# A feed-forward opening that starts two products of the second pair early, and a reordered ending

### Which function is being tuned?

```python
x = x + rms_norm(mix_out, norm_mix_post[l])
h = rms_norm(x, norm_ffn_pre[l])
gate = causal_dwconv(jnp.einsum("btd,df->btf", h, ffn_w_gate[l]), ffn_conv_w[l], ffn_conv_b[l])
up = jnp.einsum("btd,df->btf", h, ffn_w_up[l])
ffn_out = jnp.einsum("btf,fd->btd", jax.nn.gelu(gate, approximate=True) * up, ffn_w_down[l])
x = x + rms_norm(ffn_out, norm_ffn_post[l])
```

### What was edited?

`early` products are G1 and G2 of pair 1 in step 0. Their weight blocks are loaded into spare space of two large tiles. The opening order becomes G1, G2 of pair 0, G1, G2 of pair 1, and then G5, G3, G6, G7, G4 of pair 0; the operands of `h` are turned in that order too, so the one made for G5 (a difference of left halves) comes third. The sums in rows that make these operands, the weight sums, the copies and the splits of VectorE and ScalarE are reordered to match. At the ending the four remainders of the second weight group are computed before the two joins instead of between them, the join of the fourth row tile comes ahead of the third tile's evictions, and the middle one of the last three stores is issued by ScalarE's queue.

```diff
 LO1, LO2, LO6 = range(40, 43)
 
 
-OPENING = [(0, q) for q in (G1, G2, G3, G7, G5, G6, G4)]
+OPENING = [(0, G1), (0, G2), (1, G1), (1, G2)] + [(0, q) for q in (G5, G3, G6, G7, G4)]
...
+        early_rows, early_lo = ({q: t[:, 12288 + Q * k:12288 + Q * (k + 1)] for k, q in enumerate((G1, G2))} for t in (h_rows, hl_flat))
...
+        def early(i, x, q):
+            return isinstance(i, int) and (i, x) == (0, 1) and q in (G1, G2)
+
...
+            sp.wait_ge(unit_done, ALL_OUT)
+            for k, q in enumerate((G1, G2)):
+                sp.dma_start(early_rows[q].rearrange("p (j n) -> p j n", j=HALF), w_up_d[:, HALF * k:HALF * (k + 1), 0:P])\
+                    .then_inc(read_back[3], 16)
...
             sp.dma_start(z_gain, row_on_all(norm_ffn_post, 0, D)).then_inc(z_gain_loaded, 16)
             sp.dma_start(x1_last, x1_d).then_inc(read_back[3], 16)
-            for k, (a, b) in enumerate(LAST_COLS):
+            for k in (0, 2):
+                a, b = LAST_COLS[k]
                 sp.wait_ge(fin_done_dve, k + 1)
                 sp.dma_start(out_d[3 * P:, a:b], acc[3][:, a:b]).then_inc(out_stored, 16)
...
@@ -1400,39 +1406,46 @@
             def need(count):
                 pe.wait_ge(h_op_lo, T_OPS + count)
 
-            def first_product(pos, turned_between=()):
-                times_h(0, 0, TURNS[2 * pos], pos, OPENING_BANKS[pos], turned_between)
+            def first_product(pos, between=None):
+                x, q = OPENING[pos]
+                times_h(0, x, q, pos, OPENING_BANKS[pos], between)
+
+            def between(*rows):
+                def turned():
+                    for turn, r in rows:
+                        turn(r)
+                return turned
 
             need(3)
-            first_product(0, (3,))
+            first_product(0, between((less_hi, 3)))
             need(4)
             first_product(1)
-            for r in range(4, 6):
-                turn_pieces(r)
-                less_hi(r)
+            first_product(2)
+            turn_pieces(4)
+            first_product(3, between((less_hi, 4)))
+            turn_pieces(5)
+            less_hi(5)
             turn_pieces(6)
-            turn_pieces(7)
             need(6)
-            first_product(2, (6, 7))
-            turn_pieces(8)
+            product(0, 0, G5, 4, between((less_hi, 6), (turn_pieces, 7)))
+            less_hi(7)
+            need(8)
+            product(0, 0, G3, 5, between((turn_pieces, 8)))
+            less_hi(8)
             turn_pieces(9)
-            need(8)
-            first_product(3, (8, 9))
-            turn_pieces(10)
+            less_hi(9)
             need(10)
-            first_product(4, (10,))
+            product(0, 0, G6, 6, between((turn_pieces, 10)))
+            less_hi(10)
             turn_pieces(11)
-            turn_pieces(12)
             less_hi(11)
+            need(12)
+            product(0, 0, G7, 7, between((turn_pieces, 12)))
             less_hi(12)
-            need(12)
-            pe.wait_ge(product_copied, copied(0, 0, G1))
-            first_product(5)
             turn_pieces(13)
             less_hi(13)
             need(14)
-            pe.wait_ge(product_copied, copied(0, 0, G6))
-            first_product(6)
+            product(0, 0, G4, 8)
             ff_step(0, len(OPENING))
             with pe.Fori(1, LAST) as i:
                 ff_step(i)
...
                     for tile in HALVES[0]:
                         act.wait_ge(tile_stored[tile], tiles_stored(tile) + 16)
-                elif r == 10:
+                elif r == 8:
                     for tile in HALVES[1]:
                         act.wait_ge(tile_stored[tile], tiles_stored(tile) + 16)
+                elif r == 10:
+                    act.wait_ge(op_done, done(0, 1, G2))
...
                     act.wait_ge(*landed(i, source))
                 else:
                     act.wait_ge(weights_summed, summed(i, sum_of(x, q)))
-                act.copy(hi_cells[hi_slot(i, pos)], cell_rows[cell_of(i, source)]).then_inc(op_hi_ready, 1)
+                rows = early_rows[q] if early(i, x, q) else cell_rows[cell_of(i, source)]
+                act.copy(hi_cells[hi_slot(i, pos)], rows).then_inc(op_hi_ready, 1)
...
@@ -1980,38 +1996,38 @@
             x1_square(2)
             pieces_rest(3)
             x1_square(3)
+            hi(0, 2)
             keep_product(0, 0, G1, 4)
-            for r in range(4, 6):
-                pieces_hi(r)
-                if r == 5:
-                    hi(0, 2)
+            hi(0, 3)
+            pieces_hi(4)
+            hi(0, 4)
+            for r in range(4, 7):
                 pieces_rest(r)
-            pieces_hi(6)
-            pieces_hi(7)
-            hi(0, 3)
-            pieces_rest(6)
+                pieces_hi(r + 1)
+            keep_product(0, 0, G5, 6)
+            hi(0, 5)
             pieces_rest(7)
             pieces_hi(8)
+            pieces_rest(8)
             pieces_hi(9)
-            hi(0, 4)
-            pieces_rest(8)
+            hi(0, 6)
             pieces_rest(9)
             pieces_hi(10)
-            hi(0, 5)
-            keep_product(0, 0, G5, 3)
             pieces_rest(10)
             pieces_hi(11)
+            keep_product(0, 0, G6, 4)
+            hi(0, 7)
+            pieces_rest(11)
             pieces_hi(12)
-            pieces_rest(11)
             pieces_rest(12)
-            hi(0, 6)
             pieces_hi(13)
+            hi(0, 8)
             pieces_rest(13)
-            hi(0, 7)
-            keep_product(0, 0, G6, 4)
-            act.wait_ge(halves_added, folded(0, 0, G2))
-            act.copy(ff_x[:, X1, :], ps[:, 5, :]).then_inc(product_copied, 1)
-            hi(0, 8)
+            hi(0, 9)
+            hi(0, 10)
+            first_tap(0, 0, 0)
+            keep_product(0, 0, G4, 4)
+            keep_product(0, 1, G1, 5)
             for k in range(len(OPENING), len(FIRST)):
                 interval(0, k)
             with act.Fori(1, LAST) as i:
@@ -2062,6 +2078,9 @@
             final_scale(2)
             for d in range(1, 4):
                 final_square(3, d)
+            act.wait_ge(fin_done_dve, 2)
+            a, b = LAST_COLS[1]
+            act.dma_start(out_d[3 * P:, a:b], acc[3][:, a:b]).then_inc(out_stored, 16)
 
 
...
@@ -2964,59 +2986,68 @@
             split_lo(*un_out(5, 3))
             mix_ms(2)
             x1_rows(2)
+            weight_sum(0, (0, S1))
             mix_ms(3)
             lo(0, 0)
             x1_rows(3)
             x1_ms(2)
             lo(0, 1)
+
+            def t1_rows(n):
+                dve.wait_ge(xn_left, 2 + n + 1)
+                dve.wait_ge(sq_done, 1 + 2 * TT)
+                dve.tensor_tensor(rows_t1[n], x_rows[:, 2 + n, LEFT], x_rows[:, n, LEFT], ALU.subtract).then_inc(h_summed, 1)
+
+            def t2_rows(n):
+                dve.wait_ge(xn_ready, 2 + TT + 2 + n + 1)
+                dve.wait_ge(h_summed, T_OPS + 1 + n)
+                dve.wait_ge(turned2, 4)
+                dve.tensor_tensor(x_rows[:, n, LEFT], x_rows[:, 2 + n, RIGHT], rows_t1[n], ALU.subtract).then_inc(h_summed, 1)
+
+            def t3_rows(n):
+                dve.wait_ge(xn_ready, 2 + TT + 4)
+                dve.tensor_tensor(rows_t3[:, n, :], x_rows[:, 2 + n, RIGHT], x_rows[:, 2 + n, LEFT], ALU.subtract).then_inc(h_summed, 1)
+
+            def t4_rows(n):
+                dve.wait_ge(h_summed, T_OPS + 3 + n)
+                dve.tensor_tensor(x_rows[:, n, RIGHT], x_rows[:, n, RIGHT], x_rows[:, n, LEFT], ALU.subtract).then_inc(h_summed, 1)
+
+            x1_scale_half(2, LEFT, xn_left)
+            x1_ms(3)
+            lo(0, 2)
+            t1_rows(0)
+            x1_scale_half(3, LEFT, xn_left)
+            t1_rows(1)
+            lo(0, 3)
+            plus_product(0, 0, G2)
             x1_scale_half(2, RIGHT, xn_ready)
-            x1_ms(3)
-            x1_scale_half(2, LEFT, xn_left)
+            weight_sum(0, (0, S2))
+            lo(0, 4)
             x1_scale_half(3, RIGHT, xn_ready)
-            weight_sum(0, (0, S1))
-            x1_scale_half(3, LEFT, xn_left)
-            weight_sum(0, (0, S2))
             weight_sum(0, (0, S4))
-            lo(0, 2)
-            dve.wait_ge(xn_ready, 2 + TT + 4)
-            dve.wait_ge(xn_left, 2 + 2)
-            dve.wait_ge(tile_stored[0], tiles_stored(0) + 16)
+            t2_rows(0)
+            lo(0, 5)
+            t2_rows(1)
+            fold_sum(0, 0, G2, IN_PARTS + 1)
+            weight_sum(0, (0, S3))
+            lo(0, 6)
             for n in range(2):
-                dve.tensor_tensor(rows_t3[:, n, :], x_rows[:, 2 + n, RIGHT], x_rows[:, 2 + n, LEFT], ALU.subtract)\
-                    .then_inc(h_summed, 1)
-            weight_sum(0, (0, S3))
+                t3_rows(n)
+            lo(0, 7)
             for n in range(2):
-                dve.tensor_tensor(rows_t1[:, n, :], x_rows[:, 2 + n, LEFT], x_rows[:, n, LEFT], ALU.subtract).then_inc(h_summed, 1)
-            lo(0, 3)
-            dve.wait_ge(turned2, 4)
```

(143 more changed lines are left out.)

9 lines of the change are left out of this document (3 added, 6 removed).

### Where does the old version spend its time?

One profiled execution on the slowest core, in us unless ns is written; L12 is line 12 of the kernel. 1 busy time (PEld: TensorE's weight loads), 2 busy tenths in 40 slices (PEclk: granted clock), 3 DMA queues, 4 the chain that ended last, 5 costly groups with the idle time before them and its releaser, 6 DMA issues.

```text
span 2702.6 us, 39695 instructions
## 1 busy us (share of the span) xinstructions
PE 2652.7 (98%) x14131; PEld 2262.6 (84%) x14131; DVE 2126.3 (79%) x2430; ACT 1433.8 (53%) x1814; POOL 308.1 (11%) x387
## 2 busy tenths in 40 slices
PE   8999999999999999999979999999999999999997
PEld 6888888888888888888868888888888888888886
DVE  7788888888666554433678898998989989898988
ACT  4365555555643332223555656656666665656663
POOL 1000000000011010000000112212121221212110
PEclk9999999999999999999999999999999999999999
DMA  5344444445534334445635679889897988879785
GB/s 183 116 144 128 144 128 140 132 133 160 202 102 132 90 133 140 140 140 181 208 94 165 205 187 204 174 219 197 195 203 189 204 180 212 196 183 215 181 203 186
DMA packets 473020, 450.62 MB, mean 167 GB/s; under 512 B 15314, under 2 KB 359510, under 8 KB 470632
## 3 DMA queue, kind: packets, MB, share of 16 engines
q1 hardware_dynamic: 417240, 329.30, 39.5%
q0 software_dynamic: 45328, 101.38, 20.6%
q10 hardware_dynamic: 10368, 18.88, 1.8%
HBM read 346.73 MB, written 102.76 MB: 166 GB/s over the span
## 4 chain that ended last, share of the span: by engine, by line
PE 45%; DVE 2%; issue 1%; ACT 1%; DMA 1%; SPq 0%; DVEq 0%; POOL 0%; ACTq 0%; POOLq 0%
PE ps L1322 20%; PE ps L1326 10%; PE ps L1390 5%; PE ps L1389 5%; PE ps L1388 5%; DVE h_rows L3042 0%; DMA h_rows<-down_products 0%; DVE cells L2831 0%; PE ps L1276 0%; DVE cell_parts L2841 0%; DMA down_products<-arena 0%; DVE h_rows L3087 0%; DVE h_rows L3092 0%; DVE arena L2845 0%; ACT cell_parts L1863 0%
## 5 line engine op out<-in xcount | busy, mean ns | idle before, releaser
L1863 ACT CAST cell_parts<-cells 128x1024 fp32r<-128x1024 f32 x325 | 341.9, 1052 | 311.4 <-PE ps L1390 129.5
L2841 DVE TENSOR_TENSOR cell_parts<-cells,cell_parts 128x1024 fp32r<-128x1024 f32 x314 | 383.4, 1221 | 78.8 <-ACT cell_parts L1863 78.8
L1322 PE MATMUL ps<-hl,cell_parts 128*128 128x512 f32 x1408 | 352.4, 392 | 2.8 <-ACT hl L1847 1.6
L2198 POOL DMA_DIRECT2D down_products<-arena x252 | 216.6, 977 | 839.1 <-ACT arena L1914 814.8
L1322 PEld LDWEIGHTS ps<-hl,cell_parts 128*128 128x128 f32 x1408 | 259.6, 189 | 54.1 <-ACT hl L1847 1.8
L2232 DVE TENSOR_TENSOR w_lo<-raw,w_hi 128x2048 fp32r<-128x2048 f32 x68 | 155.7, 2290 | 150.0 <-ACT w_hi L1494 145.8
L1322 PE MATMUL ps<-h_t,cell_parts 128*128 128x512 f32 x1056 | 265.3, 393 | 3.9 <-issue 2.6
L1322 PEld LDWEIGHTS ps<-h_t,cell_parts 128*128 128x128 f32 x1056 | 194.9, 189 | 43.0 <-issue 3.0
L1390 PE MATMUL ps<-cell_parts,act_rows_parts 128*128 128x512 f32 x560 | 221.1, 395 | 0.0
L1388 PE MATMUL ps<-cell_parts,act_parts 128*128 128x512 f32 x560 | 220.9, 394 | 0.0
L1494 ACT CAST w_hi<-raw 128x2048 fp32r<-128x2048 f32 x69 | 131.6, 1908 | 150.4 <-PE ps L943 106.7
(11 more groups left out here) (373 smaller groups left out, 5513.1 us busy)
## 6 DMA issues: line engine op xcount, KB each, us to landing
down_products<-arena POOLq DMA_DIRECT2D x280, 256.0 KB, 5.6
quads<-in_w_in SPq DMA_DIRECT2D x116, 512.0 KB, 4.2
cells<-in_ffn_w_down SPq DMA_DIRECT2D x80, 512.0 KB, 6.4
cells<-in_ffn_w_gate SPq DMA_DIRECT2D x77, 512.0 KB, 6.5
cells<-in_ffn_w_up SPq DMA_DIRECT2D x66, 512.0 KB, 6.5
arena<-in_ffn_w_down SPq DMA_DIRECT2D x64, 512.0 KB, 5.7
raw<-in_w_in SPq DMA_DIRECT2D x30, 1024.0 KB, 6.0
raw<-in_w_out SPq DMA_DIRECT2D x24, 1024.0 KB, 5.0
```

Of the source, the lines that this page charges most:

```text
L1322: return pe.matmul(ps[:, bank, :], part_hi[:, j, :], h[:, j, :, :].rearrange("p r t -> p (r t)"), start=opens, stop=(j == HALF - 1), skip_ ...
L1863: act.copy(hi_cells[hi_slot(i, pos)], cell_rows[cell_of(i, source)]).then_inc(op_hi_ready, 1)
L2198: pool.dma_start(dst, src, accum_op=ALU.add).then_inc(acc_added[s], 16)
L2841: dve.tensor_tensor(cell_lo[cell_of(i, source if apart is None else apart)], cell_rows[cell_of(i, source)], f32(hi_cells[hi_slot(i, pos)]) ...
```

### How fast was the old version?

| what | value |
|---|---|
| median of 3 runs | 2705.32 us (2704.44 to 2706.18) |
| the profiled execution, its own time | 2704.22 us |
| its span | 2702.6 us |
| TensorE matmul busy | 2652.7 us (98%) |
| VectorE busy | 2126.3 us (79%) |
| ScalarE busy | 1433.8 us (53%) |
| mean granted TensorE clock | 0.995 of full speed |
| TensorE busy from 1345 to 1418 us (the opening) | 53.61 us of 73 |
| TensorE busy from 2652 to 2682 us | 28.46 us of 30 |
| TensorE busy from 2682 to 2702.6 us | 5.70 us of 20.6 |

### Faster or slower?

New time over old: 1.0015, so close to no change.

| | kernel before | changed kernel |
|---|---|---|
| median of 20 runs | 2705.28 us (2703.22 to 2707.06) | 2709.84 us (2706.5 to 2711.38) |
| ratio to before, 95% interval | | 1.0015 [1.0009, 1.0021] |
| profiled execution, own time and span | 2704.22 and 2702.6 us | 2710.92 and 2709.3 us |

The change made the kernel about 4.6 us slower. The two profiles can be cut at places that both have: the first turn of the opening, the first down product behind it, and the first matmul of the ending.

What follows compares the result with a forecast made beforehand. TensorE was taken as the bound over nearly the whole span, with gains only where it waits: 6.5 us in the opening plus 2.2 in the ending, together 8.7 off 2705.3, giving 2696.6 us, between 2690 and 2702.

Steps and rivals of the forecast that it cites:

- All nine products of the new opening done at about 1401 us: Opening: following the new order, its nine products finish at about 1401 us, against 1406.12 us before.
- the 6.5 us counted for the opening: Opening: total gain expected from earlier products and a smaller loss in the rest of pair 1, 6.5 us.
- The reading of the kernel before: Opening before: gaps of 5.41 us before the third operand's transposes, 2.58 before G6, 4.49 before the second pair's G7.
- Short idle stretches that keep the clock low: Opening: VectorE and ScalarE wait for each other, the opening's whole gain is lost, pair 1 ends later; about 2706 us.
- Pair 1 loses 1 to 2 us less: Rest of pair 1: loses perhaps 1 to 2 us less than before, G7 still waiting some microseconds as VectorE limits.
- The ending gains 2.2 us: Ending: last tile's join moved ahead lets ScalarE's scaling start some 2 us sooner; with the store, 2.2 us gained.
- The store on ScalarE's queue adds 0.2 us to the gain: Ending: issuing a store from ScalarE adds perhaps 0.2 us, counted within the ending's 2.2 us.

### Why was the prediction wrong?

It gave 2696.6 us, between 2690 and 2702, with 0.74 for a gain; the kernel took 2709.84, 4.6 us more than before. The loss is in the opening: with the opening changed alone the kernel took 2708.62 us for 2704.92 of the kernel before on the same chip. The main cause is TensorE's clock. In the new order TensorE waits again and again for 1.1 to 1.6 us, and in the profiled execution the granted clock fell to about half behind these waits, so that products of the first pair took 3.4 to 3.7 us for eight matmuls instead of 2.1. With useless matmuls in the waits, which keep the clock up and take no wait away, the kernel took 2704.16 us, and the loss was gone. The second cause made it worse: the first pair's G4 waited 5.70 us for VectorE to add G7's product to the sums. With that addition moved ahead the kernel took 2706.49 us, and with both repairs 2703.22 (ratio 0.9993 [0.9984, 1.0003]). So the two repairs undo the loss, but the gain that was forecast for the opening still did not come: the second pair's G7 then waited 6.99 us (third point below).

- **All nine products of the new opening done at about 1401 us, 56 us after the first turn: wrong as the kernel stands, right for its order.** The changed kernel needed 68.6 us (before 61.4). With G7's addition moved ahead and useless matmuls in the waits it needed 56.4. The step that failed, and with it the 6.5 us counted for the opening, was to let each product of the new order start when its operands were copied out, at full clock. The wait of G4 for G7's addition was left out: VectorE has four other operations to do ahead of it, and cannot start the first of them for 5.47 us, because ScalarE rounds the block late. The reading of the kernel before named the wrong products here: the gap of 2.58 us and the 3.65 us behind it belong to G4, the last of the first pair, and not to G6, and the 5.41 us stand before the transposes of the fourth operand, not the third. So G4 was late and slow already, and the new order made its wait longer, 5.70 for 2.58 us.
- **Short idle stretches that keep the clock low: named as the way to lose, and given too little weight.** It was priced at about 2706 us, which was short as well. The products G3, G6 and G7 took 3.67, 3.67 and 3.44 us in the profile, and 2.11 to 2.12 in another execution of the same opening, and useless matmuls in the waits brought the median down by 5.7 us, which holds G4's slow start as well. The kernel before pays this too, at 3.65 us for its G4, so a lower clock was not new, but its share grew: the mean over the 73 us was 0.86 instead of 0.92. The Trainium skill, in TensorE: Matmul & The Clock Gate, section "A second HAM failure mode: psum-queue depth-cycling", tells of a kernel whose clock goes up and down because TensorE idles briefly between groups of matmuls; the trace of the changed kernel agrees, with a granted clock of 0.53, 1.00, 0.53, 0.97 and 0.56 in turn during G3, behind it, during G6, behind it and during G7.
- **Pair 1 loses 1 to 2 us less, because its G7 should still wait some microseconds for a busy VectorE: the wait was seen, its size and its reason were not.** It was 4.31 us for 4.49 before, and it grew to 6.99 with both repairs, when the products ahead of it came sooner: the nine products stood done 4.9 us sooner than before, but this G7 began only 1.3 us sooner. It is not VectorE's total work that sets it, as was argued (busy 45.73 of 73 us in the changed kernel, for 52.70), but one place in the order: ScalarE stood 4.87 us waiting for the fourth weight sum of the second pair, with the copy of G6 behind it, which G7 needs. With that sum made earlier in VectorE's order, on top of both repairs, G7 began 3.7 us sooner still and the kernel took 2699.21 us for 2704.96 beside it.
- **The ending gains 2.2 us: the chain was right, its end was not.** VectorE's last operation did come 2.9 us sooner in the ending. But the join moved ahead also delays the first square of the third tile, behind which ScalarE scales the first two; their 1 MB stores start 0.8 us later while everything else is sooner, and the last store lands 5.7 us behind VectorE instead of 3.5. The ending is 0.65 us shorter in the two profiles, which is within its scatter, and no gain shows in the times. With those scalings put ahead of the third tile's squares, on top of both repairs of the opening, the first store began 8.7 us sooner in the ending and the kernel took 2698.65 us instead of 2703.22 (the kernel before took 2704.96 and 2704.92 beside them).
- **The store on ScalarE's queue adds 0.2 us to the gain: not seen, and not run alone.** The DMA engines are busy to 0.99 of their time from 2690 to 2705 us in the changed kernel, at 202 GB/s. The Trainium skill, in DMA: Bandwidth & Descriptors, section "Issuing engines are not separate DMA queues", says that transfers begun by different engines run on the same 16 DMA engines; the trace agrees: from 2704 to 2707 us the transfers begun by GpSimd, SyncE and ScalarE took 28, 47 and 18% of the time of the same 16 engines.

Two things stay open. How much of the 4.6 us is the clock and how much the late addition cannot be split exactly: the repair of the clock alone took away all of it and the repair of the addition alone 3.0 us, but the clock is low behind the long wait too (0.50 during G4), and both end at pair 1's G7. And the parts of the ending were not run one by one.

### What carries over to other kernels?

When work is brought forward into a gap, follow the engines that free its buffers and make its operands in their own order, one row further than the products that were moved: an engine that stands waiting for one late sum also holds back the work listed behind it, and here that took back the gain twice (waits of 5.47 and 4.87 us). A chain with many waits of a microsecond costs more than the waits, since the products behind them can run at half clock (3.67 us for 2.11 here); filling them with matmuls that do nothing is a cheap test of how much. At an ending that stores several megabytes, look at when the first store starts, and not only at when the last result is ready: here a last result 2.9 us sooner gave nothing measurable, while the first store 8.7 us sooner, with the last result another 2.6 us sooner, gained 4.6 us.

### What did the runs show of the hardware that was not expected?

- The clock fell to 0.53 behind idle times of 1.12 and 1.61 us in one execution, with no longer gap since the opening began, and stayed at full speed behind the same idle times in another execution of the same opening (3.67 and 2.11 us for the same eight matmuls).
- 45 matmuls that compute nothing, put into those waits, made the kernel 5.7 us faster by the medians, and its times lay within 2.6 us (10 runs) instead of 4.9 (20 runs). That the matmuls narrow the spread is not shown: with fewer of them and the addition of G7 moved ahead it was 3.9 us, and with the weight sum moved as well 4.6.
